# Forward transforms of a long convolution as three products of rounded parts

### What is the reference?

```python
def _hyena_filters(length, f_w1, f_b1, f_w2, f_b2, f_w3, f_freq):
    ...
    h = (h @ f_w3).astype(jnp.float32)
    deltas = jnp.linspace(HY_MIN_DECAY, HY_MAX_DECAY, D_MODEL, dtype=jnp.float32)
    window = jnp.exp(-t * jnp.abs(deltas)[None, :])
    return h[:, :D_MODEL] * window, h[:, D_MODEL:] * window

def _bidir_long_conv(u, h_fwd, h_bwd, bias):
    b, length, ch = u.shape
    n = 2 * length
    k = jnp.concatenate([h_fwd, jnp.zeros((1, ch), jnp.float32), h_bwd[1:][::-1]], axis=0)
    kf = jnp.fft.rfft(k, n=n, axis=0)
    u32 = u.astype(jnp.float32)
    uf = jnp.fft.rfft(u32, n=n, axis=1)
    y = jnp.fft.irfft(uf * kf[None], n=n, axis=1)[:, :length]
    return (y + u32 * bias.astype(jnp.float32)).astype(u.dtype)
```

### Which lines change?

Each forward table is split into a leading part (rounded) and a trailing part (the rest, rounded), and so is each operand: ScalarE copies it to a rounded type, and VectorE or GpSimd subtracts the copy from the original, into `z` itself. Each product of a transform becomes three matmuls of rounded operands: leading table by leading part, trailing table by leading part, leading table by trailing part. TensorE does the first two of a block before it waits for the trailing parts. The leading parts of the filter stand where `kf` is kept afterwards, those of the input where the taps were; so ScalarE keeps three filter blocks one block later, and one block of `yf` moves into `u`. The tables in two parts (5.8 MB) are loaded by GpSimd at the start of each half, in three pieces; the inverse's tables go into the same room in each half, the first two thirds after the fifth input block is transformed, the last third after the seventh.

```diff
+INPUT_SUMS = (2, 3, 0, 1, 4, 5, 6, 7)
+Y_SLOT = (0, 1, None, 2, 3, 4, 5, 6, 8)
+GROUP_AT = (0, 1024, 2048, 5120, 8192)
+FWD_SIZE = 11264
...
+FWD_PIECES = (0, 5120, 8192, FWD_SIZE)
+INV_AT = (0, 2048, 5120)
...
-        fwd = m.sb("fwd", [P, 2, FW])
+        with ExitStack() as rounded:
+            rates, win_r, ut_r, taps_r, z_r, kf_ctx_r = [
+                rounded.enter_context(nc.sbuf_tensor("conv_rounded_" + name, shape, F32R)) for name, shape in CONV_TILES]
+        rates_f, win, ut, taps, z, kf_ctx = [m.sb(name, shape) for name, shape in CONV_TILES]
+        kf_r = keep["hyena_work_r"][:, :].rearrange("p (b c n) -> p b c n", b=8, c=2)
...
-        inv = m.sb("inv", [P, 3, 4, HALF])
+        inv = [rates_f[:, at:at + 4 * HALF].rearrange("p (c n) -> p c n", c=4) for at in INV_AT]
...
             def _(sp):
-                sp.dma_start(fwd[:, :, :], io["fwd"].rearrange("p (a b) -> p a b", a=2)).then_inc(s_fwd, 16)
...
                     if h == 0:
-                        sp.dma_start(inv04[:, :, :, :].rearrange("p a b c -> p (a b c)"), io["inv04"]).then_inc(s_inv, 16)
-                        sp.dma_start(inv[:, :, :, :].rearrange("p a b c -> p (a b c)"), io["inv"]).then_inc(s_inv, 16)
+                        sp.dma_start(inv04[:, :, :, :].rearrange("p a b c -> p (a b c)"), io["inv04"]).then_inc(s_in04, 16)
...
+                    sp.wait_ge(s_ud, h * BLOCKS + 5)
+                    sp.dma_start(rates_f[:, 0:8 * HALF], io["inv"][:, 0:8 * HALF]).then_inc(s_inv, 16)
+                    sp.wait_ge(s_ud, h * BLOCKS + 7)
+                    sp.dma_start(rates_f[:, INV_AT[2]:INV_AT[2] + 4 * HALF], io["inv"][:, 8 * HALF:12 * HALF]).then_inc(s_inv, 16)
...
-                            for n, (a, b) in enumerate(terms):
-                                ins = pe.matmul(pb[:, lo + part, :], a, b, start=(n == 0), stop=(n == len(terms) - 1))
+                                for which, table in ((own, 0), (other, 1 + part)):
+                                    src = 2 * (group - 1) + which
+                                    terms += [(part, (group, table, half, c), leading(src, c), trailing(src, c)) for c in range(2)]
+                        seen = set()
+                        if lead_ready[at]:
+                            pe.wait_ge(s_zh, h * 18 + lead_ready[at])
+                        for which in range(2):
+                            for part, table, lead, _ in terms:
+                                pe.matmul(pb[:, lo + part, :], fwd(which, *table), lead, start=part not in seen, stop=False)
+                                seen.add(part)
+                        by_dve, by_pool = trail_ready[at]
+                        if by_dve:
+                            pe.wait_ge(s_ld, h * 7 + by_dve)
+                        if by_pool:
+                            pe.wait_ge(s_lp, h * 11 + by_pool)
+                        for n, (part, table, _, trail) in enumerate(terms):
+                            last = n + 1 == len(terms) or terms[n + 1][0] != part
+                            ins = pe.matmul(pb[:, lo + part, :], fwd(0, *table), trail, start=False, stop=last)
                         ins.then_inc(counter, 1)
...
-                    pe.wait_ge(s_tap, h * TAP_TILES + 2)
-                    pe.wait_ge(s_fwd, 16)
-                    transform(ORDER, lambda s, c: z[:, s, c, :], lambda c: taps[:, 16 + c, :], s_kd, filter_free, h)
-                    pe.wait_ge(s_u, h * 16 + 16)
-                    transform(U_ORDER, lambda s, c: z[:, s, c, :], lambda c: ut[:, 0, :] if c == 0 else None, s_ud, input_free, h)
-                    pe.wait_ge(s_inv, 32)
+                    pe.wait_ge(s_fwd, h * 48 + 48)
+                    transform(ORDER, lambda n, c: kf_r[:, n, c, :], lambda n, c: z_r[:, n, c, :],
+                              (lambda c: kf_ctx_r[:, c, :], lambda c: taps_r[:, 16 + c, :], 2),
+                              (1, 2, 3, 5, 0, 7, 0, 9, 0),
+                              ((0, 1), (1, 0), (0, 2), (2, 3), (0, 0), (4, 0), (0, 0), (0, 5), (0, 0)), s_kd, filter_free, h)
+                    transform(U_ORDER, lambda n, c: lead_slots[:, n, c, :], lambda n, c: z_r[:, n, c, :],
+                              (lambda c: win_r[:, 0, :], lambda c: ut_r[:, 0, :], 1),
+                              (10, 12, 13, 0, 14, 16, 0, 18, 0),
+                              ((0, 6), (5, 7), (6, 0), (0, 0), (7, 0), (0, 9), (0, 0), (0, 11), (0, 0)), s_ud, input_free, h)
+                    pe.wait_ge(s_in04, 16)
+                    pe.wait_ge(s_inv, h * 32 + 32)
...
             def _(act):
...
-                    for at, blk in enumerate(ORDER):
-                        act.wait_ge(s_kd, h * BLOCKS + (at + 1))
-                        act.activation(kf(blk), pb[:, 2 * (at % 3):2 * (at % 3) + 2, :], ACT.Copy
-                                       ).then_inc(s_ke, 1)
+                        if n == 5:
+                            act.activation(kf_ctx_r[:, :, :], taps[:, 16:18, :], ACT.Copy).then_inc(s_zh, 1)
+
+                    def lead_filter(n):
+                        act.wait_ge(s_zk, h * 8 + (n + 1))
+                        act.activation(kf_r[:, n, :, :], z[:, n, :, :], ACT.Copy).then_inc(s_zh, 1)
+
+                    def keep_filter(at):
+
+                        act.wait_ge(s_kd, h * BLOCKS + (at + (2 if ORDER[at] in (2, 4, 6) else 1)))
+                        act.activation(kf(ORDER[at]), pb[:, 2 * (at % 3):2 * (at % 3) + 2, :], ACT.Copy).then_inc(s_ke, 1)
+
+                    def lead_input(i):
+                        n = INPUT_SUMS[i]
+                        act.wait_ge(s_zu, h * 8 + (i + 1))
+                        act.activation(lead_slots[:, n, :, :], ut[:, 7:9, :] if n == 3 else z[:, n, :, :], ACT.Copy).then_inc(s_zh, 1)
+
+                    lead_filter(0)
+                    lead_filter(1)
+                    keep_filter(0)
+                    lead_filter(2)
+                    lead_filter(3)
+                    keep_filter(1)
+                    keep_filter(2)
+                    lead_filter(4)
+                    lead_filter(5)
+                    keep_filter(3)
...
+                    keep_filter(6)
+                    for i in range(4):
+                        lead_input(i)
+                    keep_filter(7)
+                    keep_filter(8)
+                    for i in range(4, 8):
+                        lead_input(i)
...
+                    def rest(n, lead, src, ready):
+
+                        dve.wait_ge(s_zh, h * 18 + ready)
+                        tt_(z_r[:, n, :, :], src, lead.bitcast(F32), ALU.subtract).then_inc(s_ld, 1)
+
+                    def rest_filter(n):
+                        rest(n, kf_r[:, n, :, :], zz(n), n + 2)
+
                     done()
                     step(tt_(b, zz(5), zz(7), ALU.add))
                     done()
-                    step(tt_(zz(0), a, b, ALU.add))
+                    tt_(zz(0), a, b, ALU.add).then_inc(s_zk, 1)
                     tt_(zz(1), a, b, ALU.subtract).then_inc(s_zk, 1)
-                    step(tt_(zz(2), zz(4), zz(6), ALU.subtract))
+                    rest_filter(0)
+                    tt_(zz(2), zz(4), zz(6), ALU.subtract).then_inc(s_zk, 1)
                     tt_(zz(3), zz(7), zz(5), ALU.subtract).then_inc(s_zk, 1)
...
+                    rest_filter(3)
...
+                    stt(zz(5), q(4), -SQ, q(2), ALU.mult, ALU.subtract).then_inc(s_zk, 1)
+                    rest_filter(4)
+                    stt(zz(6), q(5), SQ, q(0), ALU.mult, ALU.add).then_inc(s_zk, 1)
+                    rest_filter(5)
...
+                    rest_input(3, 12)
+                    rest_input(0, 13)
+                    rest_input(1, 14)
                     dve.wait_ge(s_kd, h * BLOCKS + BLOCKS)
...
+            @block.gpsimd
+            def _(pool):
+                def rest(h, out, src, lead, ready):
+
+                    pool.wait_ge(s_zh, h * 18 + ready)
+                    pool.tensor_tensor(out, src, lead.bitcast(F32), ALU.subtract).then_inc(s_lp, 1)
+
+                def rest_block(h, n, lead, ready):
+                    rest(h, z_r[:, n, :, :], z[:, n, :, :], lead[:, n, :, :], ready)
+
+                for h in range(2):
+                    if h:
+
+                        pool.wait_ge(s_iv, h * CT_HALF)
+                    for a, b in zip(FWD_PIECES, FWD_PIECES[1:]):
+                        pool.dma_start(rates[:, a:b], io["fwd"][:, a:b]).then_inc(s_fwd, 16)
+                    rest(h, taps_r[:, 16:18, :], taps[:, 16:18, :], kf_ctx_r[:, :, :], 1)
+                    for n in (1, 2, 6, 7):
+                        rest_block(h, n, kf_r, n + 2)
+                    rest(h, ut_r[:, 0, :], ut[:, 0, :], win_r[:, 0, :], 10)
+                    for n, ready in ((2, 11), (4, 15), (5, 16), (6, 17), (7, 18)):
+                        rest_block(h, n, lead_slots, ready)
```

More of the change, by code:

```diff
@@ L917 @@
 WITH_ORIGIN = (8, 0)
+INPUT_SUMS = (2, 3, 0, 1, 4, 5, 6, 7)
+Y_SLOT = (0, 1, None, 2, 3, 4, 5, 6, 8)
```

(121 more changed lines are left out.)

### What does the profiler show before the change?

One profiled execution on the slowest core, in us unless ns is written; L12 is line 12 of the kernel. 1 busy time (PEld: TensorE's weight loads), 2 busy tenths in 40 slices (PEclk: granted clock), 3 DMA queues, 4 the chain that ended last, 5 costly groups with the idle time before them and its releaser, 6 DMA issues. The chain is left out here.

```text
span 3822.7 us, 58326 instructions
## 1 busy us (share of the span) xinstructions
PE 3459.3 (90%) x23815; PEld 2912.5 (76%) x23815; DVE 1830.8 (48%) x3035; ACT 1275.9 (33%) x2048; POOL 368.1 (10%) x355
## 2 busy tenths in 40 slices
PE   4999898979499999998799999789997499999996
PEld 2999744448399999997699999656665499999995
DVE  6232365655533333333544545599994533333333
ACT  4222312114133333333542233266764133333332
POOL 0000000000011111111010010000000011111111
PEclk6999899989699999999799999899996699999998
DMA  6565312045488888885334443487765388888885
GB/s 230 168 211 193 126 43 74 0 152 196 173 282 288 289 289 288 292 289 172 88 106 133 147 136 104 147 330 257 254 232 198 131 290 290 290 290 290 291 290 195
DMA packets 412150, 787.67 MB, mean 206 GB/s; under 512 B 22007, under 2 KB 107708, under 8 KB 411723
## 3 DMA queue, kind: packets, MB, share of 16 engines
q1 hardware_dynamic: 383436, 699.06, 52.1%
q0 software_dynamic: 28368, 86.61, 7.9%
q10 hardware_dynamic: 208, 0.10, 0.0%
HBM read 676.79 MB, written 108.90 MB: 206 GB/s over the span
## 5 line engine op out<-in xcount | busy, mean ns | idle before, releaser
L2028 PEld LDWEIGHTS moe_banks<-moe_xt,mix_ring 128*128 128x128 f32 x8192 | 1012.0, 191 | 5.5 <-issue 3.3
L2028 PE MATMUL moe_banks<-moe_xt,mix_ring 128*128 128x144 f32 x8192 | 1013.3, 287 | 3.1 <-ACT moe_xt L2063 3.1
L62 PE MATMUL ssdin_banks<-h_leading,ssdin_w_split 128*128 128x384 f32 x1920 | 412.0, 344 | 0.0
L2050 PE MATMUL moe_banks<-moe_down_parts,moe_hid_parts 128*128 128x512 f32 x1536 | 357.5, 392 | 0.0
L2108 DVE TENSOR_TENSOR moe_hid<-moe_banks,moe_sg 128x128 f32<-128x128 f32 x256 | 74.7, 292 | 581.8 <-ACT moe_sg L2086 581.8
L62 PEld LDWEIGHTS ssdin_banks<-h_leading,ssdin_w_split 128*128 128x128 f32 x1920 | 337.2, 188 | 14.4 <-issue 13.6
L2050 PEld LDWEIGHTS moe_banks<-moe_down_parts,moe_hid_parts 128*128 128x128 f32 x1536 | 285.8, 188 | 71.4 <-issue 13.2
L2098 DVE TENSOR_TENSOR moe_down_parts<-mix_ring,moe_down_parts 128x2048 fp32r<-128x2048 f32 x128 | 292.3, 2283 | 0.0
L2987 PE MATMUL scan_banks<-scan_w,scan_yc 128*128 128x512 f32 x576 | 254.8, 596 | 0.0
L62 PE MATMUL hyin_banks<-h_leading,hyin_w_split 128*128 128x384 f32 x1152 | 238.1, 338 | 11.5 <-DVE hyin_w_split L751 11.5
L1995 POOL DMA_INDIRECT x_dram<-moe_yc,mix_idx_quarter x128 | 167.5, 1309 | 817.0 <-DVE moe_yc L2119 787.8
(11 more groups left out here) (411 smaller groups left out, 4357.2 us busy)
## 6 DMA issues: line engine op xcount, KB each, us to landing
mix_ring<-in_moe_w_gate SPq DMA_DIRECT2D x64, 2048.0 KB, 7.8
mix_ring<-in_moe_w_up SPq DMA_DIRECT2D x64, 2048.0 KB, 12.7
mix_ring<-in_moe_w_down SPq DMA_DIRECT2D x64, 2048.0 KB, 16.0
early_ring<-in_ada_w SPq DMA_DIRECT2D x96, 512.0 KB, 6.6
scan_cum<-row_dram SPq DMA_DIRECT2D x36, 1024.0 KB, 6.3
ssd_w<-in_ssd_in_w SPq DMA_DIRECT2D x40, 512.0 KB, 4.3
s_dram<-ssdin_work SPq DMA_DIRECT2D x64, 256.0 KB, 2.0
scan_states<-s_dram SPq DMA_DIRECT2D x32, 512.0 KB, 7.8
```

What stands on the lines that cost most here:

```text
L62: ins = pe.matmul(out(piece), w_at(w[a], k), h_k(h[b], k, piece), start=(k == 0 and a == 0 and b == 0), stop=(k == KD - 1 and a == 1))
L2028: ins = pe.matmul(pb[:, 2 * (f % 2) + j, 0:SLOTS], ring[:, 2 * half + j, k, col:col + P], xt[:, k, :], start=(k == 0), stop=(k == KD - 1))
L2050: ins = pe.matmul(pb[:, LAT_BANK[half], :], hid_parts[:, a, k, :], wd[:, half, b, k, :], start=(k == 0 and a + b == 0), stop=(k == KD - 1 ...
```

### How long did it take before?

| | before |
|---|---|
| time, median of 3 runs | 3824.2 us (3822.23 to 3826.69) |
| profiled execution, its own time | 3824.72 us |
| its span in the trace | 3822.7 us |
| TensorE busy | 3459.3 us (90%) |
| VectorE busy | 1830.8 us (48%) |
| ScalarE busy | 1275.9 us (33%) |
| GpSimd busy | 368.1 us (10%) |
| mean granted TensorE clock | 0.938 |

### Faster or slower?

The kernel needs nearly the same time, 0.42% less.

| | before | after |
|---|---|---|
| time, median | 3823.68 us (6 runs, 3820.37 to 3826.69) | 3807.02 us (6 runs, 3806.13 to 3810.16) |
| ratio, 95% interval | | 0.9958 [0.9945, 0.9971] |
| profiled execution, its span | 3824.72, 3822.7 us | 3810.16, 3808.4 us |
| TensorE, VectorE busy | 3459.3, 1830.8 us | 3424.1, 1885.6 us |
| ScalarE, GpSimd busy | 1275.9, 368.1 us | 1309.5, 432.8 us |

The account below looks back on a forecast made before the run. The prediction took TensorE to set the pace of the forward transforms. A 42 us gain less 6 us of stalls left 36 us net, so 3824 - 36 = 3788 us, range 3776 to 3808.

Parts of the forecast that it names:

- Three matmuls of rounded operands at 0.233 us each: Forward transforms: three matmuls, 0.70 us, replace each full product of 0.85 to 0.91 us; 21 us saved per half, 42 in all.
- The new tables, loaded twice, are in place in time: Table loads, 5.8 MB per half: about 18 us, 25 us with the input, just what the projection of the taps gives.
- ScalarE's copies (1.04 to 1.06 us measured) and VectorE's own differences (1.21 us) stay beside TensorE: Forward transforms: leading copies cost ScalarE about 1.0 us each, differences cost VectorE 1.16 us each, both beside TensorE's work.
- VectorE multiplies an input block in 3.9 us against TensorE's 5.6: Input's transform: VectorE's product of a block takes 3.9 us, TensorE's 24 matmuls 5.6 us, so TensorE still leads.
- Stalls of 3 us per half, 6 in all: Filter's first blocks and after the ninth filter block: 3 us per half taken off the gain, 6 us in all.
- The strongest way to the other side: Forward transforms: slow GpSimd differences hold up VectorE, TensorE idles over 25 us per half, about 3835 us; chance of slower 0.04.

### Why the forecast had the direction right and the size wrong

The main cause: the change as built gained 16.7 us and not 36, because GpSimd's eleven differences per half held up VectorE, and VectorE's delay stopped TensorE for 6.03 us in the middle of each input transform, with slow matmuls behind. With those eleven differences done by VectorE instead, the kernel took 3789.3 us, 35.1 us less than before; with the last four of each half moved alone, 3794.1 us; with GpSimd's differences cut to 16 of 512 columns, 3791.2 us. Each is 13 to 18 us below the 3807.0 us of the change.

The 3807.0 us lie only 1 us below the upper end of the stated range, 3776 to 3808, and the gain is less than half of the 36 us forecast.

Point by point:

- Three matmuls of rounded operands at 0.233 us each for a full product of 0.85 to 0.91 us, 42 us gained in all before stalls: nearly right. An undisturbed block of 24 matmuls took 5.44 us, 0.227 us each, where it took 16 x 0.424 = 6.8 us before. In the version without GpSimd's differences the first half's transforms took 90.7 us with 6.5 us of waits, so 84.2 us of matmuls against 104.5 before: 20.3 us gained, where 21 were forecast per half.
- The new tables, loaded twice, are in place in time: right. TensorE began the filter's transform in both halves straight after the last projection of the taps; no wait for the tables shows.
- ScalarE's copies (1.04 to 1.06 us measured) and VectorE's own differences (1.21 us) stay beside TensorE: nearly right. The differences do, but two of ScalarE's leading parts per half are on the path of the filter's transform: TensorE waits 13.1 us for them over both halves, where it waited 8.2 us for VectorE's sum before, 4.9 us more.
- VectorE multiplies an input block in 3.9 us against TensorE's 5.6, so TensorE still leads: right from the fifth block of the input on, wrong at the fourth. That block waits for the first product, and this came 15.5 us after the ninth filter block (538.16 to 553.67). With all differences on VectorE it came 9.3 us after, just in time: VectorE's four sums and the product fit there, but leave no room for a delay.
- Stalls of 3 us per half, 6 in all, with GpSimd's differences unpriced ("ten", in fact eleven per half): this step failed. Waits of TensorE grew by 18.9 us over both halves, 12.1 of them at the input's fourth block. A difference of 128 x 1024 took GpSimd 2.3 to 3.4 us, and meanwhile a VectorE operation with two SBUF inputs took 3.43 us instead of 1.22, or 2.58 instead of 0.69. Three such operations lay between the ninth filter block and TensorE's fourth input block: 2.21 + 1.89 + 2.14 = 6.2 us, and TensorE was idle for 6.03. The clock added to it: the granted clock fell to a mean of 0.65 behind the pause, and 16 matmuls took 6.00 us instead of 3.79 (6.23 in the second half). That is 8.2 us in the first half and 8.5 in the second, 16.7 us in all; moving just those four differences gave back 12.9 us.
- The strongest way to the other side, GpSimd holding up VectorE until TensorE is idle over 25 us per half, named the mechanism and set its size three times too high. A bound of what each held-up operation costs, put on the chain to the fourth block, would have made it part of the forecast.

What the other seven differences per half cost is not settled. Moving them too brought the median down by 4.8 us, but the phase in the trace by only 1.4 us; single rows show them at work (3.08 and 3.40 us instead of 1.22 at the taps and the filter's fourth sum). Nor was it tried to keep the differences on GpSimd and start them at other times.

### What carries over to other kernels?

Work given to an idle GpSimd is not free for VectorE: wherever GpSimd operations that read SBUF overlap VectorE's operations with two SBUF inputs on a path that another engine waits for, count a delay for each operation that is held up, here 1.9 to 2.2 us. Here 1.2 us of VectorE's own time was cheaper than 2.3 to 3.4 us of GpSimd's. When a change makes the leading engine faster, go through its waits block by block, since a stage's averages do not show the one block whose operands now come last; and add what the matmuls behind a pause lose to the clock, here 2.2 and 2.4 us behind pauses of 6 us.

### What was not expected of the hardware?

- The hold goes by where the operands lie, not by the size of the operation: with GpSimd busy, VectorE's operations that read PSUM and SBUF kept 0.68 us, while those of the same size that read SBUF twice went from 0.69 to 2.58 and 2.83 us.
- GpSimd is slowed as well: four differences in a row took 11.21 us, 2.8 each, and two in the filter 6.76 us, 3.4 each, against 2.34 us for one whose start VectorE didn't contest.
